# Own tokens scaled by VectorE, squares summed piece by piece, own norm ahead of the split, and ones multiplied while the first weights load

## What was changed

The scaled tokens `xg` move from ScalarE to VectorE. ScalarE squares the own tokens tile by tile, and VectorE adds each square to a running sum instead of one reduction over all. The ones product for the sum goes into the middle of unit 1. The subtraction that makes the tail of `hc` moves behind the first two gate outputs. ScalarE takes the own square root ahead of the token pieces, and token piece 4 and 5 are squared later, piece 5 behind the head of unit 7. The load of token piece 5 moves from behind unit 5 to behind unit 7. TensorE does 18 products of 128x128 ones before the first unit.

```diff
@@ -92,6 +92,7 @@
     JOBS.append(("unit", _s))
     JOBS += [("part", _d) for _d in PARTS_AFTER.get(_s, ())]
 RAW, RING = 4, 4
+WARM_UP = 18
 REUSED_AFTER = {9: 6, 10: 7}
 XC_PIECES, XO_PIECES = 4, 2
 SPLIT = ((0, 0), (0, 1), (1, 0))
@@ -184,6 +185,7 @@
         tmp_o = flat[:, KD * OUTER:(KD + 4) * OUTER].rearrange("p (i t) -> p i t", t=OUTER)
         sum_o = at_f.rearrange("p d t -> p (d t)")[:, DFT_TILES * HALO - OUTER:]
         outer_squares = ps[:, 7, 0:OUTER]
+        own_squares = ps[:, 6, 0:HALO]
         outer_mean = ps[:, 0, 0:OUTER]
 
 
@@ -262,7 +264,8 @@
         y_added, diag_done = sem("y_added"), sem("diag_done")
 
 
-        SQ_OUTER = 1 + FOLD * NT
+        SQ_TILE = KD
+        SQ_OUTER = SQ_TILE + FOLD * NT
         SQ_X2 = SQ_OUTER + KD
         SQ_Y = SQ_X2 + KD
 
@@ -270,7 +273,7 @@
 
 
         V_CUTS, K_CUTS = 10, 3
-        TOKENS_AFTER = {1: (0,), 2: (1, 2), 3: (3,), 4: (4,), 5: (5,), 8: (6,), 9: (7,), 10: (8,), 12: (9,), 13: (10, 11),
+        TOKENS_AFTER = {1: (0,), 2: (1, 2), 3: (3,), 4: (4,), 7: (5,), 8: (6,), 9: (7,), 10: (8,), 12: (9,), 13: (10, 11),
                         14: (12, 13), 15: (14, 15)}
         TABLES_AFTER = 12
 
@@ -626,10 +629,25 @@
 
             V.memset(ones[:, :], 1.0).then_inc(filled, 1)
             V.memset(f32(qbd.rearrange("p a c -> p (a c)")), 0.0).then_inc(filled, 1)
-            dve.wait_ge(sq_done, 1)
-            V.tensor_reduce(tmp[:, 0], sq_c.rearrange("p k t -> p t k"), AX.X, ALU.add).then_inc(sumsq_in, 1)
-            dve.wait_ge(hc_head, 1)
-            V.tensor_tensor(hc[:, 1], xg[:, :, :], f32(hc[:, 0]), ALU.subtract).then_inc(hc_tail, 1)
+            def own_tokens(k):
+                V.tensor_scalar(xg[:, k], xc[:, k], g1[:, k:k + 1], None, ALU.mult).then_inc(xg_done, 1)
+
+            def own_square(k):
+                dve.wait_ge(sq_done, k + 1)
+                if k < KD - 1:
+                    after(V.tensor_tensor(own_squares, own_squares, sq_c[:, k], ALU.add))
+                else:
+                    V.tensor_tensor(tmp[:, 0], own_squares, sq_c[:, k], ALU.add).then_inc(sumsq_in, 1)
+
+            dve.wait_ge(const_in, 16)
+            for k in range(KD):
+                if k % (KD // XC_PIECES) == 0:
+                    dve.wait_ge(xc_in[k * XC_PIECES // KD], 16)
+                own_tokens(k)
+                if k > 2:
+                    own_square(k - 2)
+            own_square(KD - 2)
+            own_square(KD - 1)
             dve.wait_ge(sum_mm, 1)
             norm(N_OWN, ps[:, 7, 0:HALO], ps[:, 7, 0:HALO], tmp[:, 2], rstd_c[:, :])
             after(V.tensor_copy(rstd_w[:, LEFT:LEFT + OWN], rstd_c[:, 1:1 + OWN]))
@@ -637,16 +655,13 @@
             def gate_linear(m):
 
                 dve.wait_ge(unit_done, FIRST["gate"] + m + 1)
-                if m == 0:
-
-                    dve.wait_ge(xg_done, KD)
                 V.tensor_tensor(gate[:, m], ps[:, job_bank("unit", FIRST["gate"] + m), 0:HALO], rstd_c[:, :],
                                 ALU.mult).then_inc(gate_lin, 1)
 
             def norm_tile(i):
                 sumsq, guess, root, t, r = (norm_small[:, j] for j in range(5))
                 mean, guess_ps, factor = (tile_norm(j) for j in range(3))
-                dve.wait_ge(sq_done, 1 + FOLD * (i + 1))
+                dve.wait_ge(sq_done, SQ_TILE + FOLD * (i + 1))
                 if i:
 
                     dve.wait_ge(combined, 4 * (i - 1) + 2)
@@ -729,6 +744,8 @@
 
             gate_linear(0)
             gate_linear(1)
+            dve.wait_ge(hc_head, 1)
+            V.tensor_tensor(hc[:, 1], xg[:, :, :], f32(hc[:, 0]), ALU.subtract).then_inc(hc_tail, 1)
             gate_linear(2)
             norm_tile(0)
             gate_linear(3)
@@ -1084,7 +1101,7 @@
             def tile_square(n):
                 i, part = divmod(n, FOLD)
                 act.wait_ge(st_in[n], 16)
-                act.wait_ge(sq_done, n + 1)
+                act.wait_ge(sq_done, SQ_TILE + n)
                 if i and part == 0:
                     act.wait_ge(mean_done, N_TILE + i)
                 nc.scalar.activation(spare, st[:, i % 2, part], ACT.Square,
@@ -1097,13 +1114,11 @@
 
             act.wait_ge(filled, 1)
 
-            nc.scalar.activation(stat[:, 0, 0:1], ones[:, 0:1], ACT.Square)
-            act.wait_ge(const_in, 16)
+            nc.scalar.activation(stat[:, 0, 0:1], ones[:, 0:1], ACT.Sqrt)
             for k in range(KD):
                 if k % (KD // XC_PIECES) == 0:
                     act.wait_ge(xc_in[k * XC_PIECES // KD], 16)
-                nc.scalar.activation(xg[:, k], xc[:, k], ACT.Copy, scale=g1[:, k:k + 1]).then_inc(xg_done, 1)
-            nc.scalar.activation(sq_c, xc, ACT.Square).then_inc(sq_done, 1)
+                nc.scalar.activation(sq_c[:, k] if k else own_squares, xc[:, k], ACT.Square).then_inc(sq_done, 1)
 
             def channel_heads():
                 act.wait_ge(chan_in, 32)
@@ -1133,19 +1148,19 @@
                 nc.scalar.activation(part_of(d), classes_out(job_bank("part", d)), ACT.Copy,
                                      scale=g1[:, m:m + 1]).then_inc(part_done, 1)
 
-            tile_square(0)
             act.wait_ge(xg_done, KD)
             nc.scalar.activation(hc[:, 0], xg[:, :, :], ACT.Copy).then_inc(hc_head, 1)
+            square_root(N_OWN, tmp[:, 2], ps[:, 7, 0:HALO])
+            tile_square(0)
             tile_square(1)
             tile_square(2)
-            square_root(N_OWN, tmp[:, 2], ps[:, 7, 0:HALO])
             tile_square(3)
-            tile_square(4)
             tile_root(0)
             scale_tokens(0, 0)
             scale_tokens(0, 1)
+            tile_square(4)
+            head(7)
             tile_square(5)
-            head(7)
             head(8)
             tile_square(6)
             head(9)
@@ -1418,6 +1433,9 @@
                     if s == 0:
                         pe.wait_ge(xg_done, k + 1)
                     last = mm(dst, source(s)[:, k], xg[:, k], start=k == 0, stop=k == KD - 1)
+                    if s == 1 and k == KD // 2:
+                        pe.wait_ge(sumsq_in, 1)
+                        column_sum(7, tmp[:, 0], HALO)
                 last.then_inc(unit_done, 1)
 
             def gate_unit(m):
@@ -1473,11 +1491,12 @@
                         pe.wait_ge(at_tail, (d - 4) // 2 + 1)
                 classes(dft_bank(d), d, (2, 3)).then_inc(dft_mm, 1)
 
+            pe.wait_ge(filled, 1)
+            for _ in range(WARM_UP):
+                mm(ps[:, 7, 0:P], ones[:, :], ones[:, :], start=True, stop=True)
             pe.wait_ge(filled, 2)
             gate_unit(0)
             gate_unit(1)
-            pe.wait_ge(sumsq_in, 1)
-            column_sum(7, tmp[:, 0], HALO)
             for m in range(2, 2 * KD):
                 gate_unit(m)
                 for d in PARTS_AFTER.get(FIRST["gate"] + m, ()):
```

## The program it belongs to

```python
def rms_norm(x, g):
    y = x * lax.rsqrt(jnp.mean(x * x, axis=-1, keepdims=True) + RMS_EPS)
    return y * g

h = rms_norm(x, norm1_g)
proj = h @ w_in                      # 1024 x 4096
u_f, q, k, v, g = jnp.split(proj, [o1, o2, o3, o4], axis=-1)
g = jax.nn.sigmoid(g.reshape(b, s, 2, D_MODEL) + b_gate)
mixed = g[:, :, 0] * (fourier_mix(u_f) @ w_fa) + g[:, :, 1] * (neighbourhood_attention(q, k, v, rpb) @ w_nb)
x = x + mixed @ w_out                # then the ConvFFN and a final rms_norm
```

## Baseline

| | us |
|---|---|
| median of 3 runs | 499.7 |
| lowest, highest | 499.12, 499.85 |
| the profiled execution: its time | 501.15 |
| the profiled execution: span of its slowest core (3) | 499.4 |
| spans of all cores, 0 to 7 | 496.7, 496.4, 496.1, 499.4, 496.5, 497.5, 498.1, 497.8 |
| TensorE (PE) busy | 477.8 (96%) |
| VectorE (DVE), ScalarE (ACT), GpSimd (POOL) busy | 276.3, 284.6, 293.1 |
| the chain that ended last: PE, DVE, ACT, DMA | 85%, 4%, 3%, 2% |
| DMA in all | 79.59 MB |

### Profiler output for the unedited kernel

How to read it: one execution, slowest core, us unless ns; L and a number is a source line. 1 busy time by engine, 2 the same in 40 slices (tenths; PEclk the granted TensorE clock), 3 DMA queues, 4 the chain that set the end, 5 groups by cost and what they waited for, 6 DMA issues and landing times.

```text
span 499.4 us, 8948 instructions; the slowest of 8 cores (496.1 to 499.4 us)
## 1 busy us (share of the span) xinstructions
PE 477.8 (96%) x3502; PEld 460.5 (92%) x3502; DVE 276.3 (55%) x607; ACT 284.6 (57%) x487; POOL 293.1 (59%) x144
## 2 busy tenths in 40 slices
PE   2989999999999999999999999999999999999993
PEld 1868999999999999898989999999999999999992
DVE  0668664964857859154884647765565565400034
ACT  3747477546545533275873676766666666534343
POOL 0007515841457217448922888798888888898820
PEclk9998888888888888999999999999999999999997
DMA  8998992207723511120452555565555555576502
GB/s 208 277 320 258 286 334 91 80 1 207 250 86 106 219 45 43 42 75 0 117 198 87 169 184 197 167 211 171 187 193 173 185 191 175 168 213 205 171 1 84
DMA packets 24377, 79.59 MB, mean 159 GB/s; under 512 B 2928, under 2 KB 6416, under 8 KB 24080
## 3 DMA queue, kind: packets, MB, share of 16 engines
q1 hardware_dynamic: 24336, 79.02, 49.7%
HBM read 77.96 MB, written 1.05 MB: 158 GB/s over the span
## 4 chain that ended last, share of the span: by engine, by line
PE 85%; DVE 4%; ACT 3%; DMA 2%; issue 2%; SPq 2%; POOL 1%; DVEq 0%; ACTq 0%
PE psum L1402 61%; PE psum L1727 12%; PE psum L1450 7%; DMA st<-in_x_all 2%; PE psum L1420 2%; ACT prob L1266 1%; PE psum L1594 1%; PE psum L1630 1%; DVE prob L887 1%; SPq L474 1%; ACT w L1078 1%; DVE psum L975 1%; POOL w L545 0%; DVE hc L967 0%; SPq L501 0%
## 5 line engine op out<-in xcount | busy, mean ns | idle before, releaser
L545 POOL TENSOR_TENSOR w<-w_raw,w 128x1024 fp32r<-128x1024 f32 x106 | 253.5, 2402 | 157.3 <-ACT w L1078 157.1
L1078 ACT ACTIVATE w<-w_raw 128x1024 fp32r<-128x1024 f32 x107 | 113.4, 1061 | 107.1 <-PE psum L1402 70.2
L1402 PE MATMUL psum<-h,w 128*128 128x258 f32 x1056 | 127.0, 282 | 0.0
L1402 PEld LDWEIGHTS psum<-h,w 128*128 128x128 f32 x1056 | 126.7, 189 | 0.1
L1402 PE MATMUL psum<-hc,w 128*128 128x258 f32 (+1 forms) x696 | 92.7, 297 | 1.4 <-issue 1.2
L1402 PEld LDWEIGHTS psum<-hc,w 128*128 128x128 f32 x696 | 91.1, 208 | 2.6 <-issue 1.6
L1727 PE MATMUL psum<-hid,w 128*128 128x256 f32 x528 | 60.3, 276 | 0.4 <-DVE w L610 0.4
L1727 PEld LDWEIGHTS psum<-hid,w 128*128 128x128 f32 x528 | 60.0, 188 | 0.6 <-DVE w L610 0.6
L1402 PE MATMUL psum<-ho,w 128*128 128x480 f32 x192 | 46.2, 400 | 0.0
L1005 DVE TENSOR_TENSOR upf<-psum,rstd 128x258 f32<-128x258 f32 x44 | 18.7, 426 | 45.7 <-PE psum L1402 45.7
L1402 PEld LDWEIGHTS psum<-ho,w 128*128 128x128 f32 x192 | 38.5, 203 | 5.5 <-issue 0.5
(11 more groups left out here) (185 smaller groups left out, 591.1 us busy)
## 6 DMA issues: line engine op xcount, KB each, us to landing
w_raw<-in_weights SPq DMA_DIRECT2D x111, 512.0 KB, 4.3
st<-in_x_all SPq DMA_DIRECT2D x16, 512.0 KB, 14.7
bias<-in_bias SPq DMA_DIRECT2D x16, 220.0 KB, 2.6
comb<-in_x_outer SPq DMA_DIRECT2D x2, 960.0 KB, 8.3
w_early<-in_weights SPq DMA_DIRECT2D x3, 512.0 KB, 20.2
tab<-in_tab SPq DMA_DIRECT2D x1, 1040.0 KB, 10.9
gates<-in_x_own SPq DMA_DIRECT2D x4, 258.0 KB, 8.4
x<-in_x_own SPq DMA_DIRECT2D x1, 1032.0 KB, 5.1
```

What stands on the lines that cost most here:

```text
L545: G.tensor_tensor(place(s, 1), source(s), f32(place(s, 0)), ALU.subtract).then_inc(w_tail, 1)
L1078: nc.scalar.activation(place(s, 0), source(s), ACT.Copy).then_inc(w_head, 1)
L1402: last = mm(dst, left(x, k), right(z, k), start=start and n == 0 and (x, z) == SPLIT[0], stop=stop and n == len(ks) - 1 and (x, z) == SPLI ...
```

## A guess before measuring

The prediction took the stretch before the split stage as bound by loading, and TensorE and its clock as the bound after. Its terms, -1.7 + 0.9 - 1.9 = -2.7 us, took 499.7 to 497.0 us, range 495.0 to 499.6.

## On the chip

The edit cost 0.62% of the run time.

| first chip | before | changed |
|---|---|---|
| runs | 7 | 7 |
| median, us | 500.29 | 501.12 |
| lowest to highest, us | 499.12 to 540.41 | 500.42 to 503.07 |
| the traced execution: its time, us | 501.15 | 500.56 |
| the traced execution: span of the slowest core, us | 499.4 (core 3) | 498.7 (core 7) |

The comparison gives a ratio of 1.0062, with a 95% interval of 1.0041 to 1.0084: slower by 0.6%. It rests on few runs, since it leaves out those in which the cores ran at unlike clocks, and with the changed kernel most did; the medians of all runs stand at 501.12 / 500.29 = 1.0017. So the change is not faster here, and the forecast of 497.0 us, with 499.6 as its upper end, missed.

What follows compares the result with a forecast made beforehand.

Steps and rivals of the forecast that it cites:

- The earlier norm brings nothing: Ahead of the 48 products before the split stage: 1.46 us of waiting goes, but units 5 and 6 then wait for weights.
- Unit 0 is bound by its tokens, and the warm clock is mostly given back there: First unit: still waits for tokens, now made by VectorE between additions, so the warm clock brings little; no size given.
- Token piece 5 out of the way brings 1.7 us, and unit 7's head, tail and products start that much earlier: Loads ahead of the split stage: 512 KB fewer before units 6 and 7, at 307 GB/s, a gain of 1.7 us.
- only the start of the split stage counts: From the split stage on: TensorE is busy almost without a gap, so its start and clock set the time.
- The ones bring the low clock forward on all cores, and it then ends earlier: -1.9 us: TensorE clock: low stretch comes earlier, where units wait for loads anyway; 10 us less at 0.81 later give 1.9 us.
- Units 5 and 6 at 0.81 give back 0.9 us: Before the split stage: units 5 and 6 at the low clock last to about 40 us, taking back some 0.9 of 1.7.
- The way to the other side: Strongest slower case: low clock starts about 7 us earlier without ending earlier, costing 1.3 us; with slower tokens 501.2 us.

## Looking back

### Why the prediction was wrong

The main cause of the outcome, no gain where 2.7 us were forecast: the time is that of the cores whose TensorE clock is granted at 0.81, and on these the Fourier products behind the split stage start when they did before. Traced on one chip, they start at 59.29 us on average on the slowest four cores with the change and at 59.51 without it, and the times are 513.29 and 513.34 us. The traces show two limits side by side. Where the clock falls near 38 us, as on the first chip, the split stage (units 7 to 12) starts earlier and then waits for weights: on the slowest core of the changed kernel 2.38 us for the tails of units 8, 10 and 11. Where it falls near 20 us and stays low, TensorE has no waits in the split stage and is itself the bound: 12.9 us for the 48 products of units 4 to 6 and 19.4 for the 144 of units 7 to 12. That the forecast gain in the clock, the larger part of the 2.7 us, didn't come is seen directly; how the gain at the start gets lost is in part argued, since the single cores differ by over 1 us between traces.

Point by point:

- **The earlier norm brings nothing.** Right on the slowest cores of the first chip, and by a load one unit earlier than said (units 5 and 6 were to wait): the 1.46 us that TensorE waited for VectorE ahead of the products of units 4 to 6 became there 1.74 us for the load of unit 4's weights. On other cores no such wait came, and over all eight these products start at 26.3 us in place of 27.8, by the norm and the ones together.
- **Unit 0 is bound by its tokens, and the warm clock is mostly given back there.** Right in its mechanism, too strong in size. The first four records took 2.06 us without the ones and 1.04 to 1.11 with them, and then TensorE waited for VectorE's tokens: 1.24 us on one core of the changed kernel without the ones, 0.89 to 2.11 on five of the first chip with them. But on one chip the changed kernel with the old load order started the products of units 4 to 6 at 26.5 us, and without the ones, in the new order, at 27.4 (means of all cores): some 0.9 us were kept. On the four slowest cores the Fourier products then started at 58.8 against 59.8 us; the times, 521.52 and 522.36 us, have ranges that overlap.
- **Token piece 5 out of the way brings 1.7 us, and unit 7's head, tail and products start that much earlier.** Right for the head: with both kernels traced on one chip, it was made at 33.7 us in place of 35.2 on average. Wrong for the products: they started 0.6 us earlier over all cores and 0.3 on the slowest four, where TensorE, at 0.81, was still at units 4 to 6 and not waiting for unit 7. The stretch ahead of the split stage was read as bound by loading, from one core whose clock fell late. The second step that failed is that only the start of the split stage counts, since TensorE is busy without a gap behind it. The row of 144 products without a wait, in the trace before, had only 0.7 to 2.9 us of slack over the weights of unit 12 on the eight cores: the head of unit 12 was made at 51.3 us on core 3, and with its 1.1 us, the tail's 2.4 and 3.3 of products the Fourier products could not have started before 58.1; they started at 60.1. And these weights came later with the change on the slowest two cores of the first chip: the head of unit 12 at 51.78 and 52.56 us, where the same cores had it at 49.49 and 49.30. 52.56 plus 6.8 is 59.4, measured 59.69. What delays them stays open; with 512 KB of tokens moved behind units 11 and 12 their heads came earlier again.
- **The ones bring the low clock forward on all cores, and it then ends earlier: -1.9 us.** Wrong, and the largest term. On the slowest cores of the first chip the clock fell near 38 us and came back near 198, as on core 3 before. On the second chip it fell just after 22 us with the ones alone added, and just after 18 with only the load order changed, on the same four cores. The premise was a pair of cores out of eight in one trace (0.81 already at 26 us), taken for an effect of what TensorE had done. The Trainium skill, "TensorE: Matmul & The Clock Gate", Part 1, says of the limiter behind this level that all-ones operands don't trip it; the traces agree as far as they go: no core was below 1.00 during the ones.
- **Units 5 and 6 at 0.81 give back 0.9 us.** Units 4 to 6 take 12.9 us where the clock falls near 20 us and 10.9 at the full clock, so two units take 1.3 us more and not 0.9. But this was so before the change too on most such cores, so it was no term of a difference.
- **The way to the other side** was priced at 501.2 us, by a low clock that starts 7 us earlier and doesn't end earlier. The time came near it (501.12 us) by chance, the mechanism didn't occur.

What stays open is the 0.6% itself. The first chip gave 1.0062 (1.0041 to 1.0084) on a few runs and 1.0017 by all; on two other chips the changed kernel stood at 504.02 against 504.46 and 513.29 against 513.34. In the two slowest runs of the changed kernel on the first chip (502.22 and 503.07 us) the slowest cores ended at 500.4 and 501.3 us, where the traced run ended at 498.7; these two were not traced, and the traced one is not slower than before (498.7 against 499.4 us). That waits for weights take back most of the earlier start on the slowest cores of that trace is shown; that anything in the change adds 0.6% is not.

Nor does the load order cost by itself, as a theory on the way had it. Alone it took 521.59 us against 522.63 on one chip, and the change with the old order 521.52: both 0.2% under the kernel before, with ranges that overlap. When 512 KB of tokens were moved behind the weights of units 11 and 12, the waits went and the head of unit 12 came 2.6 us earlier on the slow cores, and these started the Fourier products within 0.2 us of where they had; but in that trace they had also started the split stage 0.6 us later.

### What to carry to other kernels

A row of products without a wait shows that TensorE was the bound at the pace it had; before an earlier start is counted as gain, ask for each later input (here load, head and tail of each unit) how much slack it had. The smallest slack caps the gain, and the change may move the inputs as well. Where the time is that of the slowest core, read the clock of every core first and cost the change on the cores at the low clock; what it does to the others is not in the time. A trait of two cores in one trace (here, when the clock falls) is no lever until a second trace shows that it moves with the code.

### What the runs showed of the hardware

- The low clock is not one state. In the traces of one program, some cores were at 0.81 from about 38 to 198 us beside others from 19 to 180 (the kernel before, first chip), or beside others that were at 1.00 from 16 to 468 us or longer (the changed kernel, same chip). Over all runs the mean clock of a core lay between 0.82 and 0.99. Both cores of a pair (0 and 1, 2 and 3, 4 and 5, 6 and 7) nearly always agree: in the changed kernel's seven runs on the first chip the pairs ended together, at 478 to 485 us or at 497 to 501.
- The Trainium skill, "TensorE: Matmul & The Clock Gate", Part 1, says that a peak-current limiter takes the whole die to 13/16 of the clock once three of its cores run dense matmuls, and holds it while the load lasts. The level agrees (0.81). The rest does not agree here: core 6 of the changed kernel went to 0.81 near 38 us while core 4 of its die, as busy, stayed at 1.00, and core 7 was back at 0.96 to 1.00 from 198 us on with TensorE busy without a gap until 220. The measurement decides.
- The chips differ by more than the change: the kernel before took 500.3, 522.6, 504.5 and 513.3 us on four of them.
- The granted clock reads 1.00 at 8 to 11 us, where the first four products of 258 columns took 2.06 us before, against 1.04 to 1.11 behind the ones. The factor of two is that between 1.2 and 2.4 GHz. The column doesn't show that the engine starts at its lower level; the duration does.
- A warm start can be lost again. On cores 3 and 4 of the changed kernel's first trace, after 6 us of ones and waits of 1.45 and 2.11 us for tokens, the granted clock went to 0.50 in the stretch from 12 to 14 us and was back at 1.00 at 16. Other cores with waits as long kept 1.00.
- What the DMA engines move while they are busy varies. On core 7 of the changed kernel, first chip, ScalarE took up two loads of equal size, one behind the other in the queue, 1.2 us apart (37.97 and 39.21) and another two 3.6 us apart (40.46 and 44.01). The engines were busy for 0.93 to 1.04 of the time, at 354 GB/s from 34 to 38 us and at 235 from 38 to 46; before, the same core had 279 and 296 GB/s in the last two stretches of 4 us.
